# A two-layer hybrid trunk on one core: x loaded between the weights, the next layer's x transposed inside the last down block, low-part matmuls last in each unit

**Profile.** The page is one execution under the profiler, slowest core; times in us unless marked ns, Lnnn a source line. Parts: engine busy times, 40 slices in busy tenths (PEclk is TensorE's granted clock), DMA queues, the critical chain, the costliest instruction groups (busy, mean ns, idle before and its releaser), DMA issues.

```text
span 2996.1 us, 40721 instructions
## 1 busy us (share of the span) xinstructions
PE 2947.6 (98%) x13441; PEld 2439.6 (81%) x13441; DVE 1762.4 (59%) x2204; ACT 1383.2 (46%) x1628; POOL 1.7 (0%) x10
## 2 busy tenths in 40 slices
PE   8999999999999999999999999999999999999999
PEld 6888777788888888888878887777888888888887
DVE  6577766576644544545565777566766454545454
ACT  4445544554444444444444455545544444444443
POOL 0000000000000000000000000000000000000000
PEclk9999999999999999999999999999999999999999
DMA  6666655575666666656556665556756666666555
GB/s 213 191 178 178 194 168 174 183 250 184 190 190 189 189 189 189 189 190 194 191 174 191 177 183 180 177 168 198 245 184 189 190 189 189 189 189 189 192 194 169
DMA packets 291262, 567.14 MB, mean 189 GB/s; under 512 B 18968, under 2 KB 61792, under 8 KB 291168
## 3 DMA queue, kind: packets, MB, share of 16 engines
q1 hardware_dynamic: 279616, 537.07, 58.9%
q10 hardware_dynamic: 11552, 28.91, 2.9%
HBM read 551.23 MB, written 14.68 MB: 189 GB/s over the span
## 4 chain that ended last, share of the span: by engine, by line
PE 93%; DVE 3%; issue 1%; ACT 1%; DMA 1%; ACTq 0%; DVEq 0%
PE acc L344 89%; PE acc L362 1%; DVE small L1049 1%; PE acc L371 1%; DVE w_lo L1049 1%; PE acc L512 1%; PE acc L369 1%; DMA xs<-in_x_dram 0%; ACT nat L670 0%; PE acc L377 0%; DVE tmp L1049 0%; ACT w_hi L670 0%; PE acc L382 0%; DVE arena L1049 0%; DVE nat L1049 0%
## 5 line engine op out<-in xcount | busy, mean ns | idle before, releaser
L1049 DVE TENSOR_TENSOR w_lo<-w_raw,w_hi 128x1024 fp32r<-128x1024 f32 x1024 | 1251.0, 1225 | 1139.2 <-ACT w_hi L670 1127.2
L670 ACT ACTIVATE w_hi<-w_raw 128x1024 fp32r<-128x1024 f32 x1024 | 1085.7, 1061 | 1529.9 <-PE acc L344 1523.8
L344 PE MATMUL acc<-w_hi,opa_hi 128*128 128x512 f32 (+1 forms) x2368 | 940.2, 397 | 6.0 <-DVE opa_lo L1120 4.5
L344 PE MATMUL acc<-w_hi,opa_lo 128*128 128x512 f32 (+1 forms) x2368 | 923.3, 390 | 0.0
L344 PE MATMUL acc<-w_lo,opa_hi 128*128 128x512 f32 (+1 forms) x2368 | 922.6, 390 | 0.0
L344 PE MATMUL acc<-w_hi,opb_hi 128*128 128x512 f32 x1728 | 675.6, 391 | 0.0
L344 PE MATMUL acc<-w_hi,opb_lo 128*128 128x512 f32 x1728 | 672.9, 389 | 0.0
L344 PE MATMUL acc<-w_lo,opb_hi 128*128 128x512 f32 x1728 | 672.8, 389 | 0.0
L344 PEld LDWEIGHTS acc<-w_hi,opa_hi 128*128 128x128 f32 x2368 | 446.8, 189 | 99.4 <-issue 8.7
L344 PEld LDWEIGHTS acc<-w_hi,opa_lo 128*128 128x128 f32 x2368 | 446.0, 188 | 93.2
L344 PEld LDWEIGHTS acc<-w_lo,opa_hi 128*128 128x128 f32 x2368 | 446.8, 189 | 87.0
(11 more groups left out here) (144 smaller groups left out, 1017.9 us busy)
## 6 DMA issues: line engine op xcount, KB each, us to landing
w_raw<-in_w_gate_up_dram SPq DMA_DIRECT2D x352, 512.0 KB, 3.6
w_raw<-in_w_in_dram SPq DMA_DIRECT2D x192, 512.0 KB, 3.7
w_raw<-in_w_down_dram SPq DMA_DIRECT2D x176, 512.0 KB, 3.8
w_raw<-in_w_in_dram SPq DMA_DIRECT2D x160, 500.0 KB, 4.3
w_raw<-in_w_branch_dram SPq DMA_DIRECT2D x64, 512.0 KB, 4.5
w_raw<-in_w_out_dram SPq DMA_DIRECT2D x64, 512.0 KB, 4.4
gate_store<-nat ACTq DMA_DIRECT2D x24, 512.0 KB, 3.3
arena<-gate_store ACTq DMA_DIRECT2D x24, 512.0 KB, 5.1
```

The costliest lines, as they stand in the source:

```text
L344: mm = pe.matmul(bank(pair, t, width), a[:, kt + k, t * P:(t + 1) * P], w[:, s, k, 0:width], start=(first and k == 0 and j == 0), stop=(la ...
L670: return act.activation(out, in_, ACT.Copy, scale=scale)
L1049: return dve.tensor_tensor(out, a, b, op)
```

**Old kernel.**

| | before |
|---|---|
| time, median of 3 (us) | 2996.56 (2996.47 to 2997.22) |
| the profiled execution's own time / its span (us) | 2997.89 / 2996.1 |
| mean granted TensorE clock | 0.997 |
| PE busy, share of the span | 2947.6 us, 98% |
| DVE busy | 1762.4 us, 59% |
| ACT busy | 1383.2 us, 46% |
| DMA, mean over the span | 189 GB/s |

**Computes.**

```python
for l in range(DEPTH):                       # DEPTH = 2
    h = _rmsnorm(x, attn_norm[l])
    x = x + _hybrid_mixer(h, lam_init, w_in[l], ...)   # starts with h @ w_in[l]
    h = _rmsnorm(x, ffn_norm[l])
    gate, up = jnp.split(h @ w_gate_up[l], 2, axis=-1)
    x = x + (jax.nn.silu(gate) * up) @ w_down[l]
```

**Modification.** Weights and x: the four chunks of x are issued on the queue of the weights, each ahead of one weight unit, and the ten gain vectors and lambda are issued there too, behind weight units of the second block. In the old code ACT issued both. The loops over the two layers are written out on every engine; inner loops stay. In a unit, the eight matmuls that read `w_hi` wait for `hi_ready` alone, and the four that read `w_lo` come last and wait for `lo_ready`. The first three chunks of the next layer's x are transposed behind units 4, 5 and 7 of the last down block, the fourth behind unit 1 of the next layer (at the start of the program chunks 0 and 1 ahead of unit 0, chunks 2 and 3 behind units 0 and 2). The operands of the down blocks move by eight column tiles (`JIT`), so that they do not collide with the new x. The squares, roots and the emptying of the first block's result come some units later.

```diff
+JIT = KT // 2
@@ sync
-            with sp.Fori(0, DEPTH) as l:
+            def load_x(j):
+                sp.dma_start(xs[:, :, j * N:(j + 1) * N], x_rows[:, :, j * N:(j + 1) * N]).then_inc(x_ready[j], 16)
...
+            for l in range(DEPTH):
+                for m in range(UB):
+                    if l == 0 and m < NC:
+                        load_x(m)
+                    unit(units(l, 0), m, win, l, m, 0, PC)
+                sp.wait_ge(gains_free, l + 1)
+                for m in range(UB):
+                    unit(units(l, 1), m, win, l, m, PC, PC)
+                    for i in range(2 * m, min(2 * m + 2, len(GAINS))):
+                        load_gain(l, i)
+                    if m == UB - 1:
+                        load_lambda(l)
@@ tensor, unit
-                pe.wait_ge(lo_ready, lo_count(n, m))
-                passes = [(op[0], w_hi), (op[0], w_lo), (op[1], w_hi)]
+                pe.wait_ge(hi_ready, n + (m + 1))
                 for k in range(KU):
                     for t in range(NT):
-                        for j, (a, w) in enumerate(passes):
-                            mm = pe.matmul(bank(pair, t, width), a[:, kt + k, t * P:(t + 1) * P], w[:, s, k, 0:width],
-                                           start=(first and k == 0 and j == 0), stop=(last and k == KU - 1 and j == 2))
+                        for j in range(2):
+                            pe.matmul(bank(pair, t, width), op[j][:, kt + k, t * P:(t + 1) * P], w_hi[:, s, k, 0:width],
+                                      start=(first and k == 0 and j == 0), stop=False)
+                pe.wait_ge(lo_ready, lo_count(n, m))
+                for k in range(KU):
+                    for t in range(NT):
+                        mm = pe.matmul(bank(pair, t, width), op[0][:, kt + k, t * P:(t + 1) * P], w_lo[:, s, k, 0:width],
+                                       start=False, stop=(last and k == KU - 1))
                 mm.then_inc(unit_done, 1)
@@ tensor, layers
-            with pe.Fori(0, DEPTH) as l:
-                for j in range(NC):
-                    pe.wait_ge(x_ready[j], l * 16 + 16)
-                    if j == NC - 1:
-                        pe.wait_ge(gnow_ready, 1)
-                    rows_to_cols(2 * j, xs[:, :, j * N:(j + 1) * N]).then_inc(x_t, 1)
+            def first_x_cols(l, j):
+                pe.wait_ge(x_ready[j], l * 16 + 16)
+                rows_to_cols(2 * j, xs[:, :, j * N:(j + 1) * N]).then_inc(x_t, 1)
+            for l in range(DEPTH):
...
+                if l == 0:
+                    first_x_cols(0, 0)
+                    first_x_cols(0, 1)
+                    pe.wait_ge(gnow_ready, 1)
+                rest = {0: lambda: first_x_cols(0, 2), 2: lambda: first_x_cols(0, 3)} if l == 0 else \
+                    {1: lambda: first_x_cols(l, 3)}
...
+                next_x = {4: lambda: first_x_cols(l + 1, 0), 5: lambda: first_x_cols(l + 1, 1),
+                          7: lambda: first_x_cols(l + 1, 2)}
                 for e in range(2):
-                    down(units(l, BLOCKS - 2 + e), 0, 1 + e, l * NF + (NF - 1 + e), False, e == 1)
+                    down(units(l, BLOCKS - 2 + e), 0, 1 + e, l * NF + (NF - 1 + e), False, e == 1,
+                         next_x if e == 1 and l + 1 < DEPTH else {})
@@ scalar, start of a layer
+                hi(n, nq, 0)
+                act.wait_ge(gnow_ready, l + 1)
+                first_x_hi(0)
+                hi(n, nq, 1)
+                first_x_hi(1)
+                hi(n, nq, 2)
+                if l == 0:
+                    first_x_hi(2)
+                    hi(n, nq, 3)
+                    first_x_hi(3)
+                else:
+                    hi(n, nq, 3)
+                    first_x_hi(2)
@@ vector, start of a layer
+                lo(units(l, 0), 0)
+                first_x_lo(0)
+                if l:
+                    x_done(l - 1, 2)
+                lo(units(l, 0), 1)
+                first_x_lo(1)
+                lo(units(l, 0), 2)
+                if l:
+                    x_done(l - 1, 3)
+                    lo(units(l, 0), 3)
+                    first_x_lo(2)
+                else:
+                    first_x_lo(2)
+                    lo(units(l, 0), 3)
+                    first_x_lo(3)
```

More of the change, by code:

```diff
@@ L269, in unit @@
                 sp.dma_start(raw[:, slot:slot + 1, :, 0:width],
-                             view[:, ds(l * per + u, 1), :, ds(col, width)]).then_inc(raw_landed[slot], 16)
-            with sp.Fori(0, DEPTH) as l:
-                with sp.Fori(0, PROJ1) as c:
-                    n = sp.snap(units(l, 0) + c * UB)
+                             view[:, l * per + u:l * per + u + 1, :, col:col + width]).then_inc(raw_landed[slot], 16)
+            def load_x(j):
+                sp.dma_start(xs[:, :, j * N:(j + 1) * N], x_rows[:, :, j * N:(j + 1) * N]).then_inc(x_ready[j], 16)
@@ new lines, in load_gain, with load_lambda @@
+            def load_gain(l, i):
+                at, (name, width) = sum(w for _, w in GAINS[:i]), GAINS[i]
+                sp.dma_start(gains[:, at:at + width],
+                             gain_of[name][l:l + 1, :].to_broadcast([P, width])).then_inc(gains_landed, 16)
+            def load_lambda(l):
+                sp.dma_start(lamb, a_lambda.rearrange("l f d -> l (f d)")[l:l + 1, :].to_broadcast([P, 4 * A_QK])
+                             .rearrange("p (f d) -> p f d", f=4)).then_inc(gains_landed, 16)
@@ new lines, in _ @@
+            x_rows = x.rearrange("a (t p) n -> p (a t) n", p=P)
+            for l in range(DEPTH):
[10 more added lines that the diff above has]
+                        load_lambda(l)
+                for c in range(2, PROJ1):
+                    n = units(l, 0) + c * UB
@@ L275, in _ @@
                     for m in range(UB):
                         unit(n, m, win, l, m, c * PC, PC)
-                with sp.Fori(0, PROJ2) as c:
-                    n = sp.snap(units(l, PROJ1) + c * UB)
+                for c in range(0, PROJ2):
+                    n = units(l, PROJ1) + c * UB
                     for m in range(UB):
                         unit(n, m, win, l, m, (PROJ1 + PROJ2 - 1) * PC - c * PC, PC)
-                with sp.Fori(0, A_HEADS) as c:
-                    n = sp.snap(units(l, B_A) + c * UB)
+                for c in range(0, A_HEADS):
+                    n = units(l, B_A) + c * UB
@@ L287, in _ @@
                     unit(units(l, B_KV), m, wkv, l, m % 2, (m // 2) * N)
-                with sp.Fori(0, C_HEADS) as c:
-                    n = sp.snap(units(l, B_C) + c * UB)
+                for c in range(0, C_HEADS):
+                    n = units(l, B_C) + c * UB
                     for m in range(UB):
                         unit(n, m, win, l, m, GATES + A_HEADS * N + c * N)
-                with sp.Fori(0, NC) as c:
-                    n = sp.snap(units(l, B_BR) + c * UB)
+                for c in range(0, NC):
+                    n = units(l, B_BR) + c * UB
                     for m, u in enumerate((2, 3, 4, 5, 6, 7, 0, 1)):
                         unit(n, m, wbr, l, u, c * N)
-                with sp.Fori(0, NC) as c:
-                    n = sp.snap(units(l, B_OUT) + c * UB)
+                for c in range(0, NC):
+                    n = units(l, B_OUT) + c * UB
                     for m in range(UB):
                         unit(n, m, wout, l, m, c * N)
-                with sp.Fori(0, NF) as c:
-                    n = sp.snap(units(l, B_FF) + c * (2 * UB))
+                for c in range(0, NF):
+                    n = units(l, B_FF) + c * (2 * UB)
                     for m in range(2 * UB):
                         unit(n, m, wgu, l, m % UB, c * N + (m // UB) * D_FF)
-                with sp.Fori(0, NF) as c:
-                    n = sp.snap(units(l, B_DN) + c * UB)
+                for c in range(0, NF):
+                    n = units(l, B_DN) + c * UB
                     for m in range(UB):
@@ L403, in need_x @@
                         pe.wait_ge(x_lo, l * (2 * NC) + (m // 2 + 1))
-                with pe.Fori(0, PROJ1 // 2) as i:
+                if l == 0:
[4 more added lines that the diff above has]
+                    {1: lambda: first_x_cols(l, 3)}
+                for e in range(2):
+                    pe.wait_ge(act_emptied, l * ACT_GROUPS + (e + 1))
+                    whole(units(l, 0), e * UB, opa, e, rest if e == 0 else {}, PC, need_x if e == 0 else None)
+                with pe.Fori(1, PROJ1 // 2) as i:
                     n = pe.snap(units(l, 0) + i * (2 * UB))
@@ L409, in _ @@
                         pe.wait_ge(act_emptied, g + (e + 1))
-                        whole(n, e * UB, opa, e, {}, PC, need_x)
+                        whole(n, e * UB, opa, e, {}, PC)
                 for i in range(PROJ2 // 2):
@@ L653, in down @@
                         for u in range(2):
-                            unit(n, m0 + 2 * c + u, opa, 4 * (kk % 2) + KU * u, c, first and u == 0, last and u == 1)
```

(46 more changed lines are left out.)

**Estimate beforehand.** PE was taken to bound the kernel, busy for 98% of the span. Gains of 7 (layer boundary), 4.5 (start) and 1 (low part of weights last) summed to 12.5 us, giving 2984.0 us, range 2979.5 to 2989.

**After the run.** Run time stayed within half a per cent, down by 0.2%.

The changed kernel takes 2991.69 us (median of 13 runs, 2988.65 to 2996.36), the kernel before 2997.84 us (13 runs, 2993.88 to 3000.64). The ratio is 0.998 with a 95% interval of 0.9973 to 0.9988: faster by 0.2%, about 6 us, where 12.5 us were forecast. The profiled execution took 2991.95 us, its span is 2990.2 us. Two executions among the experiments, 3411.49 us with the old order of matmuls and 3282.11 us of the kernel before, ran at a mean granted clock of 0.81 and 0.85 and are left out of the ratios.

The account below looks back on a forecast made before the run.

Parts of the forecast that it names:

- The layer boundary: Between layers: 4.5 us waiting for the low part of x and 2.7 us at lower clock go; 7 us gained.
- The start: Program start: chunk 0 and weight unit 0 first in the queue, first unit at about 11; 4.5 of 8 us counted.
- the waits for w_lo: Within units: putting the weights' low part last can absorb PE's 1.5 us of waiting; 1 us counted.
- Only PE's idle stretches and its slow stretches can give time: Whole kernel: arithmetic unchanged, PE busy 98% of the span, matmuls within units 0.227 us apart without a gap.
- The strongest way to the other side: All 1,024 units: new matmul order costs 0.02 us each, gives 20 us back, ends at 3004; chance of slower 0.04.
- The waits in attention stay: Attention: 20.8 us of PE waits for DVE remain, since the change leaves softmax and row staging alone.

**Why the prediction was wrong.**

The forecast was 2984.0 us, 12.5 us less than before, in a range of 2979.5 to 2989; it came to 2991.69 against 2997.84 in the same series, 6.2 us less. The direction was right and both gains came; the sum left out what came back.

- The layer boundary was to give 7 us: 4.5 of waiting for the low part of x and 2.7 of matmuls at the lower clock behind it. It gave 7.3, from the last down block of layer 0 to the second projection block of layer 1. This step held, and the 32 transposes cost no more between units than in one run.
- The start was to give 4.5 us, and the waits for w_lo 1. Together they gave 7.5: the first projection matmul began at 12.48 us instead of 18.73, and the later chunks of x held up next to nothing (0.2 us of waiting). The term was sized too low in one place: I had the first unit run at the slow pace, but the clock had risen by then, and its matmuls started 0.23 us apart. That part is luck of the execution: in two of the five profiles that start this way the clock fell within the first unit, which then took 5.15 us and not 3.6. What the low part last is worth by itself no time shows: with the old order put back in the changed kernel one wait of 1.9 us returned in its profile, and the kernel took 2991.73 us against 2991.90.
- "Only PE's idle stretches and its slow stretches can give time", with matmuls 0.227 us apart within units, was the step that failed, taken with the assumption that the stretches left alone stay as they are. They gave back 8.8 us. The profile before had the trap in it: in its projection blocks PE had 360 matmuls in 80 us (2.68 us for a unit of twelve, 0.223 each), not the 0.227 us of the prediction, which is right for the 512-column units and for a part of the 500-column ones alone, units 1 to 5 of the program among them. After the change the same blocks had 355 in 80 us and 2.72 us for a unit, 2.0 us lost in layer 0 and 1.7 in layer 1.
- The strongest way to the other side was a cost of the new matmul order, 0.02 us in each unit. Something like it was seen, 0.04 us in each projection unit, but it is not the order's. With the old order put back in the changed kernel, both layers still had 354 and 355 matmuls in 80 us; with the new order alone in the kernel before, both had 360. Where the wait at the layer boundary alone was put back (3.5 us), layer 1 went to 360 and layer 0 stayed at 355. So the order is cleared. The pace changes at breaks in PE's stream, a stop or a run of transposes, and which one follows depends on the one before it: at the start of layer 1 the same eight transposes led from 2.68 to 2.72 us in four executions without the stop and from 2.71 to 2.68 in the one with it. In layer 0 it is luck as well: of four profiles with the same instructions up to there, one had units of 2.68 us from 29.57 us on and three had 2.72. That the kernel before had the faster pace in both layers was then its good fortune, and that the lost stops took it away is argued for layer 0 and seen once for layer 1.
- "The waits in attention stay" held for most of their length (20.8 us of waits for softmax and staging became 21.4; one wait for VectorE rose from 3.8 to 5.1 us in all; it stayed at 3.7 with the new order alone, so it belongs to the rest of the change, and why is open). It missed that the clock may or may not fall behind each. The profile before had three falls in attention and a double one at the boundary; both profiles of the changed kernel have five in attention, up to 1.7 us each. At one wait of 1.9 us that both profiles have, eight transposes took 1.05 us before and 1.74 after. The mean granted clock of the timed executions, 0.9974 before and 0.9972 to 0.9975 after, did not rise though the boundary's 6.8 us at half clock had gone. With the wait at the boundary put back the profile still had five falls in attention, with the new order alone in the kernel before two.

The main cause of the outcome, then: stops of PE at the start of the program and at the layer boundary were taken away and gave 14.8 us (18.73 to 12.48 us for the first unit and a wait for w_lo less; 4.5 us of waiting and the slow matmuls behind it), and 8.8 us were lost again where PE never or still had to wait: 3.7 to the slower of two paces of 500-column units (355 instead of 360 matmuls in 80 us) and 5.1 in attention, of which some 2.1 are longer waits and the rest two more falls of the clock. That the pace is not a matter of the matmul order is shown by swapping the order both ways; what picks the pace in a given execution is not known. That the falls in attention are more with the change is what the seven profiles show (4 or 5 against 2 or 3); why, and whether it would happen in another kernel, is open. I didn't try to move the waits in attention.

The Trainium skill, "TensorE: Matmul & The Clock Gate", section "Back-to-back issue gap", puts the distance of single matmuls at the full clock at the columns divided by 2.4, plus 2.5 ns; my estimate from it is 211 ns for 500 columns and 216 for 512. Here each matmul stands in a stream and has a weight load of its own, and the rows show more: 223 or 227 ns for 500 columns and 227 for 512. The measurement decides.

The Trainium skill, "TensorE: Matmul & The Clock Gate", section "Part 1: The HAM clock gate", calls the number of matmuls that run at the lower clock run-variable. The traces agree: the first unit of the changed kernel ran at the full clock in its profile, while in the kernel with the wait at the boundary put back, which is the same up to there, the clock stood at 0.83 from 10 to 20 us, and six of the unit's twelve matmuls ran at the lower one.

**What to carry to other kernels.**

Before you sum what a change gives, count the instructions that the limiting engine starts per stretch, in stretches that the change leaves alone too. Two stretches that are both 100% busy at full clock can differ by 1.5% in pace, and taking a stop away can change the pace behind it, for the worse too.

When a gain is made of short stops, set aside part of it: each stop that stays may or may not pull the clock down behind it, by up to 1.7 us here, and that differs between two runs of one kernel. Compare the mean clocks of many runs, not two profiles.

**What the runs showed of the hardware that was not expected.**

A stream of 500-column float32 matmuls, each with its own weight load, has two steady paces: starts 226 and 221 ns apart in turn (223.3 on average, 2.68 us for twelve), or 226.7 ns throughout (2.72 us), which is the pace of 512 columns too. It keeps one over hundreds of matmuls. It was seen to change behind a stop of 0.8 us, behind eight transposes (from the faster to the slower at 1505.74, and the other way at 1512.94 where a 3.5 us stop had come shortly before), and behind two and behind four idle transposes; not behind every one, and once, at 29.57 in the run with idle transposes, with no break to be seen. What the state is, the traces do not show.

Waits of equal length, at the same place in the program, were followed by a fall of the clock in one execution and not in another: 1.9 us with a fall and 1.89 without, and 3.5 us without at a place where 4.5 us had one.
